# Order of the conv's last taps and the pooling sums in a mixing stage, and the root of its norm on GpSimd

## What was changed

In the mixing stage of each layer of the second block:

- VectorE's order becomes: five taps, low splits M0+18 and M0+19, the add of `conv_p` (now signalling `conv_added`), the last ten taps, whose last instruction signals `conv_done`, low split M0+20.
- GpSimd's pooling sums wait for `conv_added` in place of `conv_done`.
- VectorE computes the variance without the factor 0.5 and signals `conv_var`; the start value and the Newton steps are gone. GpSimd, after its last pooling operation, waits for `conv_var` and takes the power -0.5, signalling `conv_rstd`. VectorE's low split M0+22 comes behind the variance.
- ScalarE's high split of M0+24 (`gate_in(12)`) comes behind the scaling of `xc`.

```diff
-DVE_B = 111
+DVE_B = 100
@@ gpsimd
                 add(sum2, pz, 1, 1)
                 pool.wait_ge(ch.sem, ch.at(l))
-                pool.wait_ge(conv_done.sem, conv_done.at(l, 1))
+                pool.wait_ge(conv_added.sem, conv_added.at(l, 1))
                 add(sum4, sum2, 2, 3)
...
                 pool.tensor_tensor(pooled[:, :, :], pooled[:, :, :], pz[:, :, POOL_PAD:], ALU.subtract).then_inc(pool_ready.sem, 1)
+                pool.wait_ge(conv_var.sem, conv_var.at(l, 1))
+                pool.tensor_tensor(cstat[:, 2, :], cstat[:, 1, :], neg_half[:, :], ALU.pow).then_inc(conv_rstd.sem, 1)
@@ scalar
                 gate_in(11)
-                gate_in(12)
                 act.wait_ge(xc_ready.sem, xc_ready.at(l, 1))
                 act.wait_ge(conv_rstd.sem, conv_rstd.at(l, 1))
                 for tt in range(TT):
                     ins = act.activation(xc[:, tt, :], xc[:, tt, :], ACT.Copy, scale=cstat[:, 2, tt:tt + 1])
                 ins.then_inc(xc_ready.sem, 1)
+                gate_in(12)
                 gate_in(13)
@@ vector
                             if (t, f) == (TAPS - 1, 1):
-                                ins.then_inc(conv_rest.sem, 1)
+                                ins.then_inc(conv_done.sem, 1)
...
                 conv_taps(5)
-                low.upto(M0 + 18)
-                conv_taps(5)
                 low.upto(M0 + 19)
-                conv_taps(5)
                 dve.wait_ge(conv_part.sem, conv_part.at(l, 1))
-                dve.wait_ge(conv_rest.sem, conv_rest.at(l, 1))
-                dve.tensor_tensor(conv_y[:, :, :], conv_y[:, :, :], conv_p, ALU.add).then_inc(conv_done.sem, 1)
+                dve.wait_ge(ch.sem, ch.at(l))
+                dve.tensor_tensor(conv_y[:, :, :], conv_y[:, :, :], conv_p, ALU.add).then_inc(conv_added.sem, 1)
+                dve.wait_ge(conv_added.sem, conv_added.at(l, 1))
+                conv_taps(10)
                 low.upto(M0 + 20)
...
-                low.upto(M0 + 22)
+                low.upto(M0 + 21)
                 dve.wait_ge(css_ready.sem, css_ready.at(l, 2))
-                dve.tensor_scalar(cstat[:, 1, :], cstat[:, 1, :], 0.5 / BW, 0.5 * EPS, ALU.mult, ALU.add).then_inc(ch.sem, ch.one())
-                dve.wait_ge(ch.sem, ch.at(l))
-                rsqrt(dve, ch, l, cstat[:, 2, :], cstat[:, 1, :], cstat[:, 3, :], conv_rstd.sem)
+                dve.tensor_scalar(cstat[:, 1, :], cstat[:, 1, :], 1.0 / BW, EPS, ALU.mult, ALU.add).then_inc(conv_var.sem, 1)
                 low.upto(M0 + 23)
```

More of the change, by code:

```diff
@@ L1738, in second_block @@
         keyT_done, keyT_ready = (sig(n, 1) for n in ("keyT_done", "keyT_ready"))
-        f_evicted, hc_ready, conv_done, pool_ready, taps_ready, conv_rest = (
+        f_evicted, hc_ready, conv_done, pool_ready, taps_ready, conv_added = (
             sig("f_evicted", 2), sig("hc_ready", 1), sig("conv_done", 1), sig("pool_ready", 1),
-            sig("taps_ready", 1), sig("conv_rest", 1))
+            sig("taps_ready", 1), sig("conv_added", 1))
         s_scaled, glu_ready = sig("s_scaled", 5), sig("glu_ready", 1)
@@ L1751, in second_block @@
         vone_ready = sig("vone_ready", 0)
-        rsum_ready, mean_ready = sig("rsum_ready", 2), sig("mean_ready", 1)
+        rsum_ready, mean_ready, conv_var = sig("rsum_ready", 2), sig("mean_ready", 1), sig("conv_var", 1)
         pmm_done, y1H_ready, y1_split = (sig(n, 1) for n in ("pmm_done", "y1H_ready", "y1_split"))
```

## The program it belongs to

```python
uv, pz, qz, kz, vz, qi, ki, wi, cz, gz = jnp.split(z, ...)
branches = (gmlp_mixer(uv, ...), pool_mixer(pz, ...),
            sparse_attention(qz, kz, vz, qi, ki, wi, rel_bias),
            conv_mixer(cz, conv_dw, conv_b, conv_ln_g, conv_ln_b))
y = sum(sigmoid(gz[n]) * (branches[n] @ w_branch[n]) for n in range(4)) @ w_out
```

## Where the time went without the edit

| What | Value |
|---|---|
| median of 3 runs | 1783.93 us (1783.9 to 1784.33) |
| the profiled execution, its time | 1785.91 us |
| the profiled execution, its span | 1784.2 us |
| TensorE matmul busy | 1775.1 us, 99% |
| VectorE busy | 1400.3 us, 78% |
| ScalarE busy | 911.5 us, 51% |
| GpSimd busy | 217.0 us, 12% |
| granted TensorE clock, mean | 0.999 |

### One profiled run, no edit

The page is one execution under the profiler, slowest core; times in us unless marked ns, Lnnn a source line. Parts: engine busy times, 40 slices in busy tenths (PEclk is TensorE's granted clock), DMA queues, the critical chain, the costliest instruction groups (busy, mean ns, idle before and its releaser), DMA issues.

```text
span 1784.2 us, 25833 instructions
## 1 busy us (share of the span) xinstructions
PE 1775.1 (99%) x9958; PEld 1584.9 (89%) x9958; DVE 1400.3 (78%) x1589; ACT 911.5 (51%) x1025; POOL 217.0 (12%) x189
## 2 busy tenths in 40 slices
PE   9999999999999999999999999999999999999998
PEld 8988989889889888899898888998899898888997
DVE  7897866678978766777789987777777789987776
ACT  5664444445645444644555646444544555645443
POOL 0000000000001000000059230000000059230000
PEclk9999999999999999999999999999999999999999
DMA  8546565565466555655555556555655555555553
GB/s 306 216 150 231 194 213 192 208 214 201 173 219 227 202 204 176 220 192 205 192 188 205 176 202 221 201 196 192 225 194 204 189 198 195 178 200 207 203 196 116
DMA packets 52146, 357.69 MB, mean 200 GB/s; under 512 B 6552, under 2 KB 6688, under 8 KB 10208
## 3 DMA queue, kind: packets, MB, share of 16 engines
q1 hardware_dynamic: 47952, 341.93, 54.5%
q0 software_dynamic: 3824, 14.59, 2.6%
q10 hardware_dynamic: 288, 0.04, 0.0%
HBM read 354.42 MB, written 2.11 MB: 200 GB/s over the span
## 4 chain that ended last, share of the span: by engine, by line
PE 93%; DVE 4%; ACT 1%; issue 0%; DMA 0%; DVEq 0%; POOLq 0%; POOL 0%; SPq 0%; ACTq 0%
PE ps L245 21%; PE ps L327 13%; PE ps L335 13%; PE ps L328 13%; PE ps L251 11%; PE ps L207 3%; PE ps L209 3%; PE ps L208 3%; PE ps L225 2%; PE ps L226 2%; PE ps L232 2%; DVE conv_y L2483 2%; DVE w_lo L182 2%; PE ps L2965 1%; PE ps L2970 1%; PE ps L2966 1%
## 5 line engine op out<-in xcount | busy, mean ns | idle before, releaser
L182 DVE TENSOR_TENSOR w_lo<-raw,w_hi 128x2048 fp32r<-128x2048 f32 x310 | 711.1, 2299 | 210.3 <-ACT w_hi L175 209.7
L175 ACT ACTIVATE w_hi<-raw 128x2048 fp32r<-128x2048 f32 x310 | 592.1, 1912 | 424.3 <-PE ps L335 173.5
L245 PE MATMUL ps<-a,w_hi 128*128 128x512 f32 x1760 | 398.2, 379 | 0.0
L245 PEld LDWEIGHTS ps<-a,w_hi 128*128 128x128 f32 x1760 | 329.4, 189 | 44.8
L327 PE MATMUL ps<-w_hi,a 128*128 128x512 f32 x592 | 226.5, 383 | 0.0
L328 PE MATMUL ps<-w_hi,a 128*128 128x512 f32 x592 | 224.4, 379 | 0.0
L251 PEld LDWEIGHTS ps<-a,w_lo 128*128 128x128 f32 x1760 | 213.5, 192 | 6.1 <-DVE w_lo L182 0.3
L327 PE MATMUL ps<-w_hi,mix 128*128 128x512 f32 x576 | 218.7, 380 | 0.0
L328 PE MATMUL ps<-w_hi,mix 128*128 128x512 f32 x576 | 218.3, 379 | 0.0
L251 PE MATMUL ps<-a,w_lo 128*128 128x256 f32 x1760 | 214.4, 275 | 0.0
L335 PE MATMUL ps<-w_lo,a 128*128 128x512 f32 x592 | 140.1, 379 | 0.0
(11 more groups left out here) (427 smaller groups left out, 2273.0 us busy)
## 6 DMA issues: line engine op xcount, KB each, us to landing
raw<-in_w_b SPq DMA_DIRECT2D x198, 1024.0 KB, 4.9
raw<-in_w_a SPq DMA_DIRECT2D x124, 1024.0 KB, 4.9
rows<-in_post_gains POOLq DMA_DIRECT2D x6, 512.0 KB, 6.9
rows<-in_rows_a POOLq DMA_DIRECT2D x2, 1028.0 KB, 8.3
raw<-in_w_a SPq DMA_DIRECT2D x4, 512.0 KB, 7.0
rows<-in_rows_a POOLq DMA_DIRECT2D x2, 1024.0 KB, 6.7
rows<-in_par_b POOLq DMA_DIRECT2D x2, 517.0 KB, 8.2
x<-in_x SPq DMA_DIRECT2D x2, 512.0 KB, 5.7
```

The costliest lines, as they stand in the source:

```text
L175: act.activation(k.w_hi[s], k.raw[:, s, :], ACT.Copy).then_inc(k.hi_ready, 1)
L182: dve.tensor_tensor(k.w_lo[s], k.raw[:, s, :], k.w_hi[s].bitcast(F32), ALU.subtract).then_inc(k.lo_ready, 1)
L245: pe.matmul(both, hi[:, kt, n * P:(n + 1) * P], k.a[:, :, kt, :].rearrange("p s (t n) -> p s n t", t=TT), start=kt == 0, stop=False)
```

## Forecast, written ahead of the run

TensorE was taken as the bound, busy for 99% of the span. Per layer +4.6 us of stall less 0.4 made +4.2, two layers +8.4, on 1783.93: 1792.3 us, in a range of 1788 to 1798.5.

## Measured

Run time went up by 0.71%.

The changed kernel takes 1796.85 us, the median of 6 runs (1795.65 to 1798.04), against 1784.33 us for the kernel before (1783.9 to 1784.66, 6 runs): a ratio of 1.0071, 95% interval 1.0061 to 1.0081. It is 12.5 us slower. I had forecast 1792.3 us, in a range of 1788 to 1798.5, with 0.85 for slower by over 0.2%.

What follows compares the result with a forecast made beforehand.

Steps and rivals of the forecast that it cites:

- What bounds the kernel: TensorE is busy for 99% of the span; its waits around the change hold 0.63 us a layer, 1.3 us in two.
- The stall before the conv's transposes: Pooling sums hold up eight of VectorE's last taps, so TensorE starts the conv's transposes 4.6 us later in each layer.
- The rival in which VectorE keeps its second input's way and GpSimd waits: Pooling sums don't hold up the taps beside them; conv ready at 996.2, time 1782.7 to 1783.9 us; chance 0.12.
- TensorE's clock: Rival: the clock falls in the new gap before the conv's transposes, 1.9 us a layer, 1796.1 us; chance 0.35.
- What follows on TensorE: Behind the gap, split 20 is done in time, so no second stall; the M0+19 stall of 0.23 us goes.
- the root: Before the transposes of `xc`: root at about 1007.7, scaling done by 1010.9, 0.4 us of stall gone, 4 us slack.

Runs made afterwards that it cites:

- the best version I could make of it: The changed kernel with the pooling sums behind the whole conv and GpSimd's power after their third operation: 1783.39 us against 1784.29 before.
- the gaps filled: The changed kernel with forty transposes of the identity, results overwritten, ahead of the conv's transposes in each layer: 1792.32 us, ratio 1.0048.
- late sums: The changed kernel with the pooling sums waiting for the whole conv (conv_done): 1791.46 us, ratio 1.0039.
- half of the sums: The changed kernel with only the first four of eight pooling operations beside the taps, the others behind the whole conv: 1789.13 us, ratio 1.0029.
- the run with one input: The changed kernel with each pooling operation, first sum included, replaced by a one-input multiplication by a constant: 1785.85 us, ratio 1.0009.
- the power alone: The kernel before with the variance, the power behind GpSimd's last pooling operation, and splits M0+22 and M0+24 moved as in the change: 1788.45 us, ratio 1.0032.

## Review

### Why the prediction was right, and where it wasn't

**What bounds the kernel**: right. TensorE's waits around the change held 1.3 us, and the best version I could make of it gains 0.9 in the medians, within the noise.

**The stall before the conv's transposes**: right in mechanism and nearly in size. One free tap, eight held up, eleven undisturbed, the conv complete at 1000.8 against 1000.9 reckoned, TensorE at 1000.83 against 1001.0: 4.42 us later in the first layer, not 4.6. In the second I took the same, and in the profiled execution it was 3.52. There the ten taps ahead of the splits took 5.81 us, not 6.85: VectorE reached them later against GpSimd's last additions, which held up fewer of them, so the conv was ready earlier relative to TensorE. That is not a property of the layer: with the root back on VectorE the two gaps were 4.41 and 4.52 us, and with the gaps filled, where the clock costs nothing, the time was 1792.32 us, the forecast's 1792.3. The late sums and the half of the sums confirm the cause by taking it away in steps: 12.6, 10.15 and 8.0 us for the twenty taps.

The rival in which VectorE keeps its second input's way and GpSimd waits did not come: the first tap started ahead of `sum4`, and still `sum4` got in after it. The two took turns by the instruction, 8 taps in 8 operations, each finishing behind the one that had started first. The Trainium skill (SBUF — State Buffer, Who interferes with whom) says that issue order decides who blocks, and not the shape of the operation. The trace agrees on the first half. On the second the run with one input differs, and the measurement decides: there the taps met operations of GpSimd that lasted 0.85 us and were lengthened by 0.14.

**TensorE's clock: the step that failed.** My sum priced the gap at its length and kept the clock; the fall had a chance of 0.35 as a rival. It came in both layers of the profiled execution of the changed kernel, and the mean clock of all six executions is down (0.996 to 0.997). So the forecast of 1792.3 us missed by 4.5 us, nearly all of it this term (4.3 in the median), and the range held only because it took in the rival. The fall cost 2.99 us in the first layer and 1.70 in the second. The rival had 1.9 for each, about the middle between nothing and 3.9 with no row to choose by; that its 1796.1 us lies 0.8 us from the measured time is in part luck. The filled gap shows the fall as a cause, not only as company. The rule of the Trainium skill (TensorE: Matmul & The Clock Gate, Why this matters for your kernels) that gaps between bursts of matmuls send the engine back to the slower clock would have given this rival the larger chance; the trace agrees, with 0.50 from 1001 to 1006.

**What follows on TensorE, and the root**: right for this kernel. No second stall behind the gap, the 0.40 us before the transposes of `xc` gone, ScalarE's scaling of `xc` starting at 1010.91 against 1010.0 reckoned, with 6 us to spare since TensorE came later still. One price was wrong without effect: GpSimd's power took 2.70 us in place of 0.56 to 0.73,

```profile
1006.13 2.70 POOL L1952 TENSOR_TENSOR cstat<-cstat,neg_half 128x2 f32<-128x2 f32 x1 [10.00 <-DVE cstat L2591]
```

because VectorE's low split M0+22 started 0.17 us ahead of it, at 1005.96, and the power ended only 0.58 us after it. I had reckoned with an idle GpSimd and not with VectorE's two-input split beside it. And in the experiments I made the same error again: I expected the power behind late pooling sums at the old time, not asking what VectorE would do with the 5 us that the Newton steps left free. It split the next chunk there and held GpSimd up by 2 us.

### What to carry to other kernels

Before work of GpSimd is moved beside work of VectorE, count the operations with two inputs in SBUF on both sides: here, in each such pair, the later one waited for the end of the earlier, so a chain that is due nowhere can take several microseconds from one that TensorE waits for. Price a new gap of TensorE not by its length alone: here gaps of 2.3 to 4.5 us brought the clock down to half in some or all executions, and that cost half to three quarters as much again (4.3 us on 8.2 in the changed kernel, 3.2 on 4.1 with the late sums). And when a step is taken off an engine, look at what moves up into its place and whom that meets.

### What the runs showed of the hardware that I had not expected

A one-input multiplication of GpSimd hardly disturbs VectorE's two-input taps: 0.14 us for the tap at its start (0.38 beside the widest), against the whole length of a two-input operation; yet a two-input split of VectorE holds up a one-input multiplication of GpSimd for its whole length (2.83 us in place of 0.93). The clock fell even where TensorE had stood still for only about 2.4 us (the late sums, with granted 0.50 from 1012 to 1015), and it fell as work resumed there (0.84 in 1011 to 1012), or after it had, in the changed kernel's second layer (0.90 in 1542 to 1543). It did not fall in every execution with such a gap: with the power alone the mean stayed at 1.0 in three of five. What decides between these I leave open. Work whose result nobody uses can pay: 4.5 us of needless transposes in each layer made the changed kernel 4.5 us faster.
